# A first weight block as a plain copy, zeros from three engines, and three first steps without own blocks

**Trace summary.** How to read it: one execution, slowest core, us unless ns; L and a number is a source line. 1 busy time by engine, 2 the same in 40 slices (tenths; PEclk the granted TensorE clock), 3 DMA queues, 4 the chain that set the end, 5 groups by cost and what they waited for, 6 DMA issues and landing times.

```text
span 853.4 us, 9539 instructions; the slowest of 8 cores (763.7 to 853.4 us)
## 1 busy us (share of the span) xinstructions
PE 765.8 (90%) x4158; PEld 393.4 (46%) x4158; DVE 204.1 (24%) x310; ACT 142.4 (17%) x212; POOL 241.5 (28%) x233
## 2 busy tenths in 40 slices
PE   6799999999999999999999999987778787877774
PEld 4577666566567676656444333322222223322221
DVE  5563472322227222222244110100000000000001
ACT  2532442112111221131242000200000000000000
POOL 8222444532333335332310222221121221211100
PEclk9999999999999999999999999999999999999998
DMA  8988899999888999999899999999999999999992
GB/s 274 411 310 333 318 379 396 410 372 361 315 345 311 350 385 369 427 425 413 358 432 429 407 427 432 430 431 430 431 429 431 430 432 431 432 429 432 430 429 115
DMA packets 34324, 331.29 MB, mean 388 GB/s; under 512 B 4069, under 2 KB 4197, under 8 KB 5738
## 3 DMA queue, kind: packets, MB, share of 16 engines
q0 software_dynamic: 31824, 322.98, 91.9%
q1 hardware_dynamic: 2458, 7.70, 2.5%
HBM read 330.13 MB, written 0.52 MB: 387 GB/s over the span
## 4 chain that ended last, share of the span: by engine, by line
PE 62%; DMA 34%; DVE 1%; issue 1%; ACT 1%; DVEq 0%; POOLq 0%; SPq 0%; ACTq 0%
DMA double<-wpairs,row_index 32%; PE bank L565 32%; PE bank L594 16%; PE bank L586 5%; PE bank L698 2%; PE bank L609 2%; DMA x_T<-x_rows 1%; PE bank L761 1%; PE bank L736 1%; DMA ring<-wstream,row_index 1%; PE bank L509 1%; PE bank L746 0%; PE bank L656 0%; PE bank L684 0%; PE bank L758 0%
## 5 line engine op out<-in xcount | busy, mean ns | idle before, releaser
L450 POOL DMA_INDIRECT ring<-wstream,row_index x134 | 146.8, 1096 | 245.4 <-PE bank L594 144.0
L565 PE MATMUL bank<-double,f_T 128*64 128x512 f32 (+1 forms) x768 | 160.8, 562 | 38.5 <-DMA double<-wpairs,row_index 38.5
L470 POOL DMA_INDIRECT double<-wpairs,row_index x87 | 86.4, 993 | 312.6 <-PE bank L565 292.8
L565 PE MATMUL bank<-ring,h_own_T 128*64 128x512 f32 x576 | 129.1, 597 | 0.4 <-DVE h_own_T L1223 0.4
L594 PE MATMUL bank<-h_hi,w_hi 128*128 128x256 f32 x384 | 112.8, 294 | 8.7 <-DVE w_lo L1249 8.7
L565 PEld LDWEIGHTS bank<-double,f_T 128*64 128x64 f32 x768 | 53.6, 136 | 141.1 <-issue 88.4
L1249 DVE TENSOR_TENSOR w_lo<-ring,w_hi 128x1024 fp32r<-128x1024 f32 x64 | 77.6, 1225 | 163.9 <-ACT w_hi L942 163.8
L594 PE MATMUL bank<-h_lo,w_hi 128*128 128x256 f32 x384 | 109.9, 286 | 0.0
L594 PE MATMUL bank<-h_hi,w_lo 128*128 128x256 f32 x384 | 109.9, 286 | 0.0
L942 ACT ACTIVATE w_hi<-ring 128x1024 fp32r<-128x1024 f32 x64 | 66.9, 1057 | 238.6 <-DMA ring<-wstream,row_index 120.7
L565 PE MATMUL bank<-double,act_T 128*64 128x512 f32 x352 | 82.3, 609 | 27.1 <-DMA double<-wpairs,row_index 27.0
(11 more groups left out here) (181 smaller groups left out, 556.5 us busy)
## 6 DMA issues: line engine op xcount, KB each, us to landing
ring<-wstream,row_index POOLq DMA_INDIRECT x134, 12.6
x_T<-x_rows SPq DMA_DIRECT2D x4, 512.0 KB, 11.4
h_tok<-x_all SPq DMA_DIRECT2D x2, 1024.0 KB, 8.3
double<-wpairs,row_index POOLq DMA_INDIRECT x87, 38.7
h_own_T<-own_rows SPq DMA_DIRECT2D x1, 512.0 KB
ws<-wsmall SPq DMA_DIRECT2D x1, 512.0 KB
w_gate_sb<-w_gate SPq DMA_DIRECT2D x1, 512.0 KB, 17.2
x_res<-x_own SPq DMA_DIRECT2D x1, 512.0 KB, 8.8
```

The costliest lines, as they stand in the source:

```text
L450: nc.gpsimd.indirect_dma_start(ring[PLACES[n][0]][:, :], None, stream_rows, bass.IndirectOffsetOnAxis(ap=row_index[:, 0:1], axis=0), eleme ...
L470: nc.gpsimd.indirect_dma_start(double[d][:, :], None, pair_rows, bass.IndirectOffsetOnAxis(ap=row_index[:, 0:1], axis=0), element_offset=m ...
L565: end = nc.tensor.matmul(acc_of(name)[j * T:(j + 1) * T, 0:width], stationary(name, k, j), w[:, i * width:(i + 1) * width], start=k == 0 a ...
```

**Old kernel.**

| | us |
|---|---|
| median of three runs | 852.47 (851.17 to 865.1) |
| the profiled execution | 855.15 |
| its span, slowest core (3) | 853.4 |
| spans of odd cores 1, 5, 7 | 848.9, 848.0, 849.4 |
| spans of even cores 0, 2, 4, 6 | 763.7 to 765.4 |
| TensorE busy in the span | 765.8 (90%) |
| GpSimd, VectorE, ScalarE busy | 241.5, 204.1, 142.4 |
| read from HBM | 330.13 MB, 387 GB/s over the span |

**Reference program.**

```python
h = rms_norm(x, g_mix[l])
z = h @ w_in[l]          # GLA q, k, v, r; NSA q and six k/v sets; gates
o_gla = gla_mixer(...)   # gated linear attention, chunks of 64 tokens
o_nsa = nsa_mixer(...)   # compressed, selected and window attention
merged = gate_a * (o_gla @ w_proj_gla[l]) + gate_b * (o_nsa @ w_proj_nsa[l])
x = x + merged @ w_out[l]
h = rms_norm(x, g_ffn[l])
x = x + (silu(h @ w_ffn_gate[l]) * (h @ w_ffn_up[l])) @ w_ffn_down[l]
return rms_norm(x, g_final)
```

**Patch.**

- Block 0 is no gather any more. ScalarE issues a plain copy into slot 0 as its first instruction, with a semaphore of its own, `first_landed`; TensorE and ScalarE wait on that for block 0. Slot 0 needs no zero.
- Seven slots are zeroed: 1, 6, 7 by GpSimd (7 later than before), 4, 5 by VectorE, 2, 3 by ScalarE, which copies the zeroed `attn`, read four times over, into them. VectorE zeroes `attn` first.
- SyncE issues quarter 1 right behind quarter 0, and quarters 2 and 3 once block 0 has landed. The own rows go out after kv block 2 has landed, just ahead of the constants.
- GpSimd waits for quarter 2 before gather 3.
- Steps 0 to 2 have no own block, steps 3 to 5 two each: the first places of the stream are kv, kv, kv, kv, own, own, kv, own, own, kv, own, own, and from place 12 on the order is that of before. `own_gains` moves from step 0 to step 2 on VectorE, ahead of `fold(1)`.

```diff
--- before.py
+++ after.py
@@ -75,7 +75,7 @@
 SLOTS, EARLY, MORE = 8, 2, 8
 
 
-POOL_ZEROES, DVE_ZEROES = (1, 4, 6, 7), (0, 2, 3, 5)
+POOL_ZEROES, DVE_ZEROES, ACT_ZEROES = (1, 6, 7), (4, 5), (2, 3)
 
 
 FFN = 6
@@ -104,7 +104,7 @@
 KV_BLOCKS = COL * KT // SB
 STEPS = len(KV_STREAM) * KV_BLOCKS
 
-RAMP, OWN_STEPS = 6, 88
+NO_OWN, RAMP, OWN_STEPS = 3, 6, 88
 WARM = 5
 FRONT, OWN_FRONT = 18, 56
 NSA_LEAD, NSA_EACH = 1, 2
@@ -133,7 +133,7 @@
 def own_of_step(s):
 
     def upto(i):
-        front = min(i, RAMP) + (OWN_FRONT - RAMP) * max(min(i, FRONT) - RAMP, 0) // (FRONT - RAMP)
+        front = 2 * max(min(i, RAMP) - NO_OWN, 0) + (OWN_FRONT - RAMP) * max(min(i, FRONT) - RAMP, 0) // (FRONT - RAMP)
         return front + (OWN_STEPS - OWN_FRONT) * max(i - FRONT, 0) // (STEPS - FRONT)
 
     first, end = upto(s), upto(s + 1)
@@ -168,7 +168,7 @@
 
 
     free, held = deque((s, 0) for s in range(SLOTS)), [0] * (SLOTS + EARLY)
-    places, done = [], 0
+    held[0], places, done = -1, [], 0
     for n in range(SINGLES):
         while not free:
             free.append((places[done][0], done + 1))
@@ -329,7 +329,7 @@
         kv_bank = [banks[2:4], banks[4:6]]
         tp = banks[6:8]
 
-        names = """const_landed rows_landed own_T_landed xT_landed0 xT_landed1 xT_landed2 xT_landed3 own_ready h_lo_ready xres_landed pool_zeroed dve_zeroed par_landed x_landed0 x_landed1 ws_landed gate_landed
+        names = """const_landed rows_landed own_T_landed xT_landed0 xT_landed1 xT_landed2 xT_landed3 own_ready h_lo_ready xres_landed first_landed pool_zeroed dve_zeroed act_zeroed par_landed x_landed0 x_landed1 ws_landed gate_landed
             masks_landed gains_landed w2_landed out_stored
             hid_zeroed attn_zeroed keep_ones keep_ready block_done acc_stored0 acc_stored1
             kv_done kv_stored0 kv_stored1 tp_ready tp_stored0 tp_stored1 dve_step act_step
@@ -405,13 +405,12 @@
                 sp.wait_ge(S[f"landed{slot}"], 16 * (held + 1))
 
             quarter(0)
-            wait_block(PLACE["kv", 0])
-            sp.dma_start(h_own_T[:, :, :], own_rows).then_inc(S["own_T_landed"], 16)
             quarter(1)
-            wait_block(PLACE["kv", 1])
+            sp.wait_ge(S["first_landed"], 16)
             quarter(2)
             quarter(3)
             wait_block(PLACE["kv", 2])
+            sp.dma_start(h_own_T[:, :, :], own_rows).then_inc(S["own_T_landed"], 16)
             sp.dma_start(const_first[:, :], consts[:, 0:FIRST]).then_inc(S["const_landed"], 16)
             sp.dma_start(ws[:, :, :], wsmall).then_inc(S["ws_landed"], 16)
             sp.dma_start(w_gate_sb[:, :], w_gate).then_inc(S["gate_landed"], 16)
@@ -436,7 +435,8 @@
             def zero(s):
                 nc.gpsimd.memset(ring[s][:, :], 0.0).then_inc(S["pool_zeroed"], 1)
 
-            zero(POOL_ZEROES[0])
+            for s in POOL_ZEROES[:2]:
+                zero(s)
             stream_rows = wstream.rearrange("n p c -> (n p) c")
 
             def gather(n):
@@ -445,6 +445,8 @@
                     pool.wait_ge(S["pool_zeroed"], POOL_ZEROES.index(n) + 1)
                 elif n in DVE_ZEROES:
                     pool.wait_ge(S["dve_zeroed"], DVE_ZEROES.index(n) + 1)
+                elif n in ACT_ZEROES:
+                    pool.wait_ge(S["act_zeroed"], ACT_ZEROES.index(n) + 1)
                 else:
                     pool.wait_ge(S["block_done"], PLACES[n][2])
                 nc.gpsimd.indirect_dma_start(
@@ -452,10 +454,12 @@
                     element_offset=n * P * SB, bounds_check=P - 1, oob_is_err=False).then_inc(S[f"landed{PLACES[n][0]}"], 16)
 
             pool.wait_ge(S["rows_landed"], 16)
-            for n in range(SLOTS):
+            for n in range(1, SLOTS):
+                if n in POOL_ZEROES[2:]:
+                    zero(n)
+                if n == 3:
+                    pool.wait_ge(S["xT_landed2"], 16)
                 gather(n)
-                if n in (1, 4, 5):
-                    zero(POOL_ZEROES[(1, 4, 5).index(n) + 1])
             nc.gpsimd.memset(ones[:, :], 1.0).then_inc(S["ones_ready"], 1)
             nc.gpsimd.memset(hid[:, :], 0.0).then_inc(S["hid_zeroed"], 1)
             nc.gpsimd.memset(chunk_keep[:, :], 1.0).then_inc(S["keep_ones"], 1)
@@ -482,7 +486,10 @@
                 used[0] += 1
                 if n < SINGLES:
                     slot, held, _ = PLACES[n]
-                    pe.wait_ge(S[f"landed{slot}"], 16 * (held + 1))
+                    if n:
+                        pe.wait_ge(S[f"landed{slot}"], 16 * (held + 1))
+                    else:
+                        pe.wait_ge(S["first_landed"], 16)
                     return ring[slot][:, :]
                 d, held, _ = PAIR_PLACES[(n - SINGLES) // 2]
                 half = (n - SINGLES) % 2
@@ -904,6 +911,12 @@
                 return t.rearrange("p f s -> p (f s)")
 
 
+            act.dma_start(ring[0][:, :], wstream[0]).then_inc(S["first_landed"], 16)
+            act.wait_ge(S["attn_zeroed"], 1)
+            for s in ACT_ZEROES:
+                zeros = attn[:, :, :].rearrange("p (a t) q -> p a (t q)", a=1).broadcast_to([P, 4, COL])
+                nc.scalar.activation(ring[s][:, :].rearrange("p (a c) -> p a c", a=4), zeros, ACT.Copy).then_inc(
+                    S["act_zeroed"], 1)
             act.wait_ge(S["par_landed"], 16)
             nc.scalar.activation(root_junk[:, :], par[:, 0:1], ACT.Square)
 
@@ -930,7 +943,10 @@
             def split(s):
 
                 slot, held, _ = PLACES[PLACE["kv", s]]
-                act.wait_ge(S[f"landed{slot}"], 16 * (held + 1))
+                if s:
+                    act.wait_ge(S[f"landed{slot}"], 16 * (held + 1))
+                else:
+                    act.wait_ge(S["first_landed"], 16)
                 for half in range(2):
                     if s:
 
@@ -1174,9 +1190,8 @@
             def zero(s):
                 nc.vector.memset(ring[s][:, :], 0.0).then_inc(S["dve_zeroed"], 1)
 
-            zero(DVE_ZEROES[0])
             nc.vector.memset(attn[:, :, :], 0.0).then_inc(S["attn_zeroed"], 1)
-            for s in DVE_ZEROES[1:]:
+            for s in DVE_ZEROES:
                 zero(s)
             dve.wait_ge(S["par_landed"], 16)
 
@@ -1405,9 +1420,8 @@
                 if s < KV_BLOCKS:
                     lower_parts(s)
                 split(s)
-                if s == 0:
+                if s == 2:
                     own_gains()
-                if s == 2:
                     fold(1)
                 if s == 3:
                     fold(2)
```

**Forecast.** Start waits for transfers, TensorE paces the middle, DMA the tail. Step 6 at 11.9 + 51.99 + 1.3 + 0.7 = 65.9 instead of 74.92 gains 9.0 us: 843.5 us from the median, range 839.5 to 849.5.

**Effect.** Run time went down by 0.61%.

| | before | after |
|---|---|---|
| median, us | 853.14 | 848.19 |
| ratio to before, 95% interval | | 0.9939 [0.9921, 0.9956] |
| the profiled execution, us | 855.15 | 846.82 |
| its slowest core | 3 | 5 |
| TensorE busy on that core, us | 765.8 | 761.4 |

The changed kernel is faster by 0.61%, about 5 us. That is inside the predicted range (839.5 to 849.5) and 4.7 us above the predicted 843.5: a gain of 5 where 9.0 was forecast. It is 2 us outside the range that the forecast gave itself (840.5 to 846.2); only what was added to it for the rivals covers it.

What follows compares the result with a forecast made beforehand.

Steps and rivals of the forecast that it cites:

- Pass-through 1 to 1: From start to end: if TensorE releases the tail's refill x us sooner, the tail ends x us sooner.
- The first rival: The tail is pinned by DMA and the start does not matter: 852.5 us; chance 4%.
- Transfers: In the opening: quarter 0 lands at 7.3 (bounds 6.5 and 9.3), block 0 and quarter 1 at 8.5.
- Clock: Before step 0: TensorE stands still 3.0 us and half a clock dip is charged, 0.7 us; no second dip.
- Steps 0 to 2 without own blocks: Early steps lose cover: step 2 starts 0.75 us late and step 3 0.55 late, cost 1.3 us.
- The sum: Start of step 6: 11.9 + 51.99 + 1.3 + 0.7 = 65.9, before 74.92, a gain of 9.0 us.
- The range's best case: Opening with quarter 0 at 6.5, no stalls and no dip: a gain of 12.0 us, 840.5 us.
- The second: Rival on the opening: sharing keeps block 0 at 11.7, step 0 starts at 14.2: 845.8 us; chance 12%.
- The third: Rival on steps 2 and 3: a new wait for block 3 or own rows, 845.7 to 850.6 us; chance 15%.
- fourth: Rival: GpSimd's wait makes block 3 so late that the kernel is slower than before, 857.5 us; chance 4%.
- The fifth: Rival on the opening: both cores of a pair draw at once, quarter 0 at 9.3, 845.5 us; chance 8%.

Runs made afterwards that it cites:

- e3: The changed kernel with one own block each in steps 0 to 5 and the own rows issued once block 0 has landed: 851.94 us, ratio 0.9967.
- e4: The kernel before with only the own-block part (none in steps 0 to 2, two each in 3 to 5): 851.67 us, ratio 0.9990.
- e2: The changed kernel with block 0 gathered first again and slot 0 zeroed by VectorE, no plain copy: 846.87 us, ratio 0.9933.
- h1: The changed kernel with ScalarE's two ring zeros given back to VectorE: 847.49 us, ratio 0.9954.
- g3: The changed kernel without GpSimd's wait for quarter 2: 847.68 us, ratio 0.9937.
- e1: The changed kernel with block 0's plain copy issued by SyncE behind quarter 0 instead of by ScalarE first: 845.78 us, ratio 0.9921.
- f4: e1 with 8 warm-up products instead of 5, and ScalarE's squares and VectorE's own_gains moved: 844.30 us, ratio 0.9895.
- f3: e2 with block 0's row indices in bounds on the even cores too, so both cores of a pair draw it: 847.94 us, ratio 0.9939.
- g1: f4 without GpSimd's wait for quarter 2: 845.99 us, ratio 0.9880.

**Why the prediction was right in direction and too large in size.**

- **Pass-through 1 to 1: right.** 4.65 us at step 6 came out as 5.0 in the medians and about 4 in the mean span, with the first pair 4.78 us sooner after the same wait (7.11 us, 7.10). Over 14 kernels and 56 working cores the span minus step 6 is 773.4 to 774.9 in 50 and at most 779.7. The first rival (tail pinned by DMA) is out.
- **Transfers: this step failed.** "Quarter 0 gets the engines first together with the block, so I put it at 7.3", with 9.3 as the upper bound. ScalarE had it at 8.7 to 10.7. The block did get the engines first (landed 8.1 us after 0.75, so at 8.9 where 8.5 was said), but quarter 0 came behind it. The bounds were too tight because they let 2.1 MB move at 426 GB/s, and from 3 to 7 us the opening moved 197 and 239 on core 5, and some 310 on average on cores 3 and 7, where quarter 0 came at 9.7 and 8.7. Missed on the way: "Gather 1 waits for two GpSimd memsets ..., 4.5". It went out at 7.61, since the 0.5 KB of indices, issued at the same moment as the copy, landed late too. On core 5 step 0 starts at 15.49 where 11.9 was said: 3.6 us.
- **Clock: the reading right, its wait wrong.** The half dip (0.7) was for 3.0 us of standing still; it became 4.7 to 7.5 us and a full dip on all four cores. On core 5, 13.32 us for 96 products that take 2 x 5.94 at full clock are 1.44; on cores 1 and 3, 14.22 and 14.11 are 2.3 and 2.2. So this term was 0.7 to 1.6 us too small on these three.
- **Steps 0 to 2 without own blocks: right.** 0.88 and 0.74 us against 0.75 and 0.55, and no transfer ends them, so the own-block cover was priced as it is. Core 7 had another gap of 1.16 us inside step 1, behind a late w_hi; what held that is not settled.
- **The sum again, core 5:** 15.49 + 51.99 + 1.62 + 1.44 = 70.54, measured 70.13; two own blocks in a row take 3.58 us and not 2 x 1.87, which is 0.5 of it. The step that cost most is quarter 0, and the clock hangs on it. The range's best case has a slip of its own: 9.0 with 0.8, 1.3 and 0.7 added is 11.8 and not 12.0.
- **Where the 5 us came from.** Not from an earlier step 0: it starts at 14.68 on average, before at 14.14. All of it is the stretch from step 0 to step 6, 60.6 before and 55.4 now: the 5.23 us hole before step 1 with its clock dip, less the two gaps. The own-block part adds 1.6 of this in the changed kernel (e3) and 0.9 alone (e4). The copy (e2), ScalarE's zeros (h1) and GpSimd's wait (g3) give nothing there, so about 3.6 us are left for the sooner quarters 1 to 3. That is by exclusion; no run made that one part alone. The rows fit it: ScalarE has quarter 1 at 13.1 to 15.2 us where it was 23.5 to 24.6, and the hole before step 1 is gone on all four cores.
- **The other rivals.** The second (copy no faster) gave 845.8 and a step 0 at 14.2. The start was indeed there (14.68), by the quarter and not by the block; in e1 and e2 it was the block. The third and fourth: no loss in the changed kernel, but the third came in e3, e4 and f4. The fifth (both cores of a pair draw) gave quarter 0 at 9.3, nearest to what was seen, but by the wrong cause: in e1 the pair draws the same bytes and quarter 0 is there at 6.2 to 7.0. Contention is seen in the rates of f3, at 0.4 us by step 6, and isn't settled.
- **What I could have weighed.** The Trainium skill, in DMA: Bandwidth & Descriptors (Issuing engines are not separate DMA queues), says that transfers end on the same 16 engines and interleave, whichever engine issued them, and that a second issuer saves only the time of issuing. The trace agrees: quarter 0 took 9.04 us instead of 4.8, and moving the copy to SyncE's own list, behind it, made step 0 earlier by 1.6 us and not later.
- **What was luck.** The forecast had weighed that quarter 0 could come with the last of the opening's bytes, and sized that at 9.3 at most. The time lies in the stated range only because rivals 2, 3 and 5, with 35% together, had widened it, and none of them came as written.

Still open: why the engines, nearly full by time, moved only about 200 to 240 GB/s in 3 to 7 us on cores 1 and 5; and what besides the length of the still stretch decides whether TensorE's clock falls.

**What to carry to other kernels.**

In the first microseconds of this kernel the order of issue mattered more than how early the big load started: put the small loads that release other work and the first operand ahead of the first large block, on whichever engine each is issued, and count every load in flight as a claim on the same engines. When filler work is taken out of the first steps, ask what it covered and which transfers it pushed back. And price a change of the start at a common later point on every working core, and over more than one execution: here the slowest core's span carried over 4 us of a tail behind the changed part, and step 0 strayed by 1.2 us with no cause in the kernel.

**What the hardware showed that I had not expected.**

- A 0.5 KB load issued at the same moment as a 1 MB copy released its gather only at 7.61 us on core 5 (5.85 to 8.48 on the working cores), and at 9.84 on core 2; with the copy issued 1.4 us later, the same gather went out at 4.46 on all four working cores.
- A 1 MB plain copy of contiguous rows was no faster in this opening than a gather of 1 MB: 8.1 us (changed kernel) and 7.95 us (e1) against 7.67.
- The clock fell after 2.22 us of standing still on one core (g1) and held after 3.47 on another (g2).
